# Leaving out TensorE's products of constants in its rests

## The edit

All products of constants are left out, at their five places in the program. Where the feed-forward stage begins, the wait for the bank into which they went is left out with them. Everything else stays: the same instructions in the same order, on every engine.

```diff
@@ block.tensor @@
-        def keep_clock(s, n):
-
-            b = open_bank(s)
-            for _ in range(n):
-                pe.matmul(bank(b)[:, 0:T], ident, iota, start=True, stop=True)
-
...
                 elif kind == "ln_back":
-                    if i == 0:
-                        keep_clock(s, 8 if a % 2 else 6)
                     for t in range(TB):
                         evacuated(("ln_turn", a, i // 2 * 2 + t))
...
-                if f["ln"] == 0 and lane is f["main"] and u == f["n"] - 1:
-                    for _ in range(3):
-                        pe.matmul(bank(4)[:, 0:T], ident, iota, start=True, stop=True)
-
             def tail():
...
         for n in range(3):
             walk(plans[n])
             if feeds[n]["routed"]:
-                spare = job_bank(("logits", n // 2, 0))
-                for _ in range(2):
-                    pe.matmul(bank(spare)[:, 0:T], ident, iota, start=True, stop=True)
                 evacuated(("rank", n // 2, 0))
-            if n == 1:
-                evacuated(("ln_turn", 2, 2))
-                for _ in range(5):
-                    pe.matmul(bank(job_bank(("ln_turn", 2, 2)))[:, 0:T], ident, iota, start=True, stop=True)
             for s in last_jobs[n]:
                 if feeds[n]["routed"] or job_bank(s) in (0, 1):
                     evacuated(s)
```

## The program it belongs to

```python
def reference(x, ...):
    # first block
    merged = sum(gates * branch_d)             # diff attention, retention, memory attention
    x = layer_norm(ALPHA * x + merged @ w_o)                       # norm 0
    x = layer_norm(ALPHA * x + hier_moe(x, ...))                   # norm 1, 16 experts
    # second block, layer 0 and layer 1
    x = layer_norm_2(ALPHA * x + (1 + g_m) * even_mixer(h, ...))   # norm 2
    x = layer_norm_2(ALPHA * x + (1 + g_f) * swiglu(h, ...))       # norm 3
    x = layer_norm_2(ALPHA * x + (1 + g_m) * spatial_gating_mixer(h, ...))  # norm 4
    return layer_norm_2(ALPHA * x + (1 + g_f) * moe_swiglu(h, ...))         # norm 5, 8 experts
```

## Baseline

| | before |
|---|---|
| time, median of 3 (lowest to highest) | 2109.17 us (2106.79 to 2110.43) |
| time of the profiled execution | 2109.06 us |
| its span | 2107.2 us |
| TensorE matmul busy | 2058.2 us, 98% |
| VectorE / ScalarE busy | 1747.1 us, 83% / 1395.8 us, 66% |
| granted TensorE clock, mean | 0.997 |
| chain that ended last | TensorE 82%, VectorE 9%, DMA 5%, ScalarE 2% |

### Its profile

The page is one execution under the profiler, slowest core; times in us unless marked ns, Lnnn a source line. Parts: engine busy times, 40 slices in busy tenths (PEclk is TensorE's granted clock), DMA queues, the critical chain, the costliest instruction groups (busy, mean ns, idle before and its releaser), DMA issues.

```text
span 2107.2 us, 27554 instructions
## 1 busy us (share of the span) xinstructions
PE 2058.2 (98%) x10972; PEld 1758.8 (83%) x10972; DVE 1747.1 (83%) x2186; ACT 1395.8 (66%) x1720; POOL 52.4 (2%) x72
## 2 busy tenths in 40 slices
PE   8999999999999989999999999999999999999997
PEld 7889999987888777888898888888888888888886
DVE  4786778779998766867767899999999999989898
ACT  4567355557777644543655787778777787878774
POOL 0000000000000000000000000000000000000000
PEclk9999999999999999999999999999999999999999
DMA  8854896669999941767617999999999999999994
GB/s 324 320 222 165 329 358 267 220 232 374 391 372 386 320 192 57 271 235 266 240 41 266 382 374 395 381 376 384 366 388 377 391 362 390 385 363 395 381 406 183
DMA packets 56796, 659.77 MB, mean 313 GB/s; under 512 B 6480, under 2 KB 7376, under 8 KB 15568
## 3 DMA queue, kind: packets, MB, share of 16 engines
q1 hardware_dynamic: 45520, 598.89, 72.9%
q0 software_dynamic: 9488, 52.96, 6.7%
q10 hardware_dynamic: 1648, 6.03, 0.8%
HBM read 646.31 MB, written 11.54 MB: 312 GB/s over the span
## 4 chain that ended last, share of the span: by engine, by line
PE 82%; DVE 9%; DMA 5%; ACT 2%; issue 1%; DVEq 0%; SPq 0%; ACTq 0%
PE psum L2724 54%; PE psum L2455 15%; DVE stage_lo L2124 5%; DMA ring<-w_in 3%; PE psum L2433 3%; PE psum L2906 1%; PE psum L2501 1%; PE psum L2373 1%; PE psum L2412 1%; DVE ring_split L1809 1%; DMA ring<-moe_w_gate_in 1%; DMA ring<-moe_w_down_in 1%; ACT stage_hi L1531 1%; DMA ring<-w_in_in 0%; DMA arena<-x_in 0%
## 5 line engine op out<-in xcount | busy, mean ns | idle before, releaser
L2124 DVE TENSOR_TENSOR stage_lo<-ring,stage_hi 128x1024 fp32r<-128x1024 f32 (+1 forms) x934 | 1094.2, 1216 | 96.4 <-ACT stage_hi L1531 84.9
L1531 ACT ACTIVATE stage_hi<-ring 128x1024 fp32r<-128x1024 f32 (+1 forms) x934 | 946.8, 1052 | 305.8 <-PE psum L2724 118.5
L2724 PE MATMUL psum<-stage_hi,x_hi 128*128 128x512 f32 (+1 forms) x1344 | 528.9, 394 | 5.5 <-DVE stage_lo L2124 4.6
L2724 PE MATMUL psum<-stage_hi,x_lo 128*128 128x512 f32 (+1 forms) x1344 | 521.1, 388 | 0.0
L2724 PE MATMUL psum<-stage_lo,x_hi 128*128 128x512 f32 (+1 forms) x1344 | 519.9, 387 | 0.0
L2724 PEld LDWEIGHTS psum<-stage_hi,x_hi 128*128 128x128 f32 x1344 | 252.5, 188 | 56.5 <-issue 4.9
L2724 PEld LDWEIGHTS psum<-stage_hi,x_lo 128*128 128x128 f32 x1344 | 252.3, 188 | 53.2
L2724 PEld LDWEIGHTS psum<-stage_lo,x_hi 128*128 128x128 f32 x1344 | 252.7, 188 | 49.1
L2455 PE MATMUL psum<-mixer_split 128*128 128x256 f32 x1392 | 268.9, 284 | 4.0 <-DVE mixer_split L1843 4.0
L2724 PE MATMUL psum<-stage_hi,h_hi 128*128 128x512 f32 x656 | 258.9, 395 | 4.6 <-DVE h_lo L2313 4.5
L2724 PE MATMUL psum<-stage_lo,h_hi 128*128 128x512 f32 x656 | 256.1, 390 | 0.0
(11 more groups left out here) (307 smaller groups left out, 1894.7 us busy)
## 6 DMA issues: line engine op xcount, KB each, us to landing
ring<-moe_w_gate_in SPq DMA_DIRECT2D x56, 2048.0 KB, 9.8
ring<-moe_w_up_in SPq DMA_DIRECT2D x56, 2048.0 KB, 9.8
ring<-moe_w_down_in SPq DMA_DIRECT2D x56, 2048.0 KB, 10.0
ring<-w_in SPq DMA_DIRECT2D x48, 2048.0 KB, 10.2
ring<-w_in_in SPq DMA_DIRECT2D x16, 2048.0 KB, 9.9
arena<-ada_w_in POOLq DMA_DIRECT2D x18, 1024.0 KB, 7.5
mixer_tiles<-ada_w_in POOLq DMA_DIRECT2D x16, 1024.0 KB, 7.4
ring<-ada_w_in SPq DMA_DIRECT2D x5, 2048.0 KB, 9.8
```

The source lines that it names most:

```text
L1531: act.activation(chunk_view(stage_hi, f, side, p, c), chunk_source(f, side, p, c), ACT.Copy)\
L2124: dve.tensor_tensor(chunk_view(stage_lo, f, side, p, c), chunk_source(f, side, p, c), chunk_view(stage_hi, f, side, p, c).bitcast(F32), AL ...
L2724: ins = pe.matmul(dst, a, b, start=start, stop=stop)
```

## Measured

Run time stayed within half a per cent, up by 0.37%.

The changed kernel took 2116.86 us (median of 13 executions, 2112.02 to 2121.77), the kernel before in the same comparison 2110.38 us (2106.79 to 2111.44): ratio 1.0037, 95% interval 1.0029 to 1.0046, slower by about 8 us by the ratio and by 6.5 us by the medians. The profiled execution took 2115.07 us, its span is 2112.2 us (2107.2 before), its mean granted clock 0.993 (0.997 before).

What follows compares the result with a forecast made beforehand. TensorE (98% busy) was taken to bound the kernel, but not where the change acts. Product time 0 us plus three to four clock falls, 3.5 x 1.7 us = 6 us, gave 2115.0 us, range 2109.0 to 2123.0.

Steps and rivals of the forecast that it cites:

- The products' own time is off the path, so that leaving out 16 us of TensorE time frees nothing.: At the norms and ahead of the feed-forward, TensorE waits for other engines; leaving out 38 products was put at 0 us.
- One fall costs 1.7 us, half of about 3.5 us at half clock.: Behind the rests, a clock fall to 1.2 GHz slows TensorE-paced work (transposes, logits, rank, gather) and so reaches the end: 1.7 us.
- Some may last two stretches: Where sparse transposes follow a rest, some clock falls may last two stretches; no separate size was given.
- side reading: At 1.2 GHz twelve products took 2.44 us; at full clock they would take about 1.3 us.
- Three to four falls, in the rests of 3 us and more; not ahead of the routed units.: Three to four falls in seven or so rests, 6 us; rests ahead of the routed units are under 2 us.
- The strongest other way: rests of 3 us are too short for the clock to fall.: With transposes around the rests, at most one fall; time within 0.2%, at 2110 us; chance of "same" 0.30.
- The fall at 747 in the kernel before shows what a long rest does.: Before sixteen products at 746.74, 2.65 us idle despite three products; clock then 1.2 GHz for about 3.5 us.
- nothing makes it really faster: For the whole kernel, the forecast saw nothing that would really shorten the time; chance of faster 0.03.

## Afterwards

### Why the prediction was right, and what it missed

The main cause of the measured loss is TensorE's clock. Without the products of constants it falls to 0.50 of full speed (1.2 GHz) behind five rests, at norms 0, 1, 2 and 4 and ahead of the feed-forward, and TensorE paces what follows. Between the same marks the five pieces grew by 1.64, 1.13, 1.32, 1.58 and 1.59 us, 7.26 us in all; the kernel became 6.5 us slower by the medians, 0.37% by the ratio. The kernel before, its first 17 and last 5 us aside, has two falls as well: one in the first routed stage's scatter, and one inside that stage, where every trace of this study has such a fall. With all products in place but 8 columns wide instead of 256, so that the instructions stayed and only their width changed, the kernel lost as much (ratio 1.0036), though its slow stretches stand in part at other places. The changed kernel's executions agree with it: the eight whose mean clock was 0.990 or less had spans of 2113.9 to 2119.4 us, the five at 0.992 or more 2109.2 to 2113.1 us.

**"The products' own time is off the path, so that leaving out 16 us of TensorE time frees nothing."** Right in substance. Norm 0's transposes wait for the normalized block with or without them: they begin 3.45 us after the norm's first transposes before and 3.44 us after. TensorE's busy time fell by 9.2 us and the span grew.

**"One fall costs 1.7 us, half of about 3.5 us at half clock."** Slightly high. A slow stretch is 3.4 us long in the changed kernel's trace, but where it begins before the rest ends, as at norm 2 by 0.6 us, its first part costs nothing. Measured were 1.1 to 1.6 us. The piece of norm 1 is the cheapest, since the wait for VectorE's split operand behind it shrank (1.16 to 0.68 us) and took up a part. "Some may last two stretches" didn't happen in this trace, but it did in others: with the norms' products alone left out, norm 4 had a slow stretch of 6.8 us and grew by 2.9 us. The forecast's side reading, that twelve products of the scatter would take about 1.3 us at full clock, was low: sixteen took 2.15 us at 1.00, so twelve take about 1.6.

**"Three to four falls, in the rests of 3 us and more; not ahead of the routed units."** In the profiled execution there were five, behind rests of 2.81 to 3.78 us, and none behind the two rests of 1.6 us ahead of the routed units. The second part isn't safe: with only the seven products around the routed stages left out, the trace has a fall behind the 1.59 us rest ahead of the second routed unit. 2115.0 us was forecast, 2116.86 us measured. That the sum came so near is in part luck. The five falls alone are 7.26 us and not 6; pieces that the forecast didn't hold (the start, the first routed stage, its scatter, the end) take 2.3 us off again in the trace; and the median execution is slower than the profiled one by 1.8 us that no trace explains.

**"The strongest other way: rests of 3 us are too short for the clock to fall."** It did not hold: at the norms and ahead of the feed-forward all five rests of that length had a fall in the profiled execution. A sixth, 3.13 us ahead of the scatter, had none, so the length alone doesn't decide.

**"The fall at 747 in the kernel before shows what a long rest does."** It did, but that rest held a gap of 2.65 us that no engine explains, and the prediction took it as a fixture. It isn't. It hangs on where TensorE's instructions stand in their stream. Counted over all matmul records from the start, it stands in front of the same one, the 4415th, in seven of the eight traces. In the five kernels with as many instructions up to there as before (four of them the same ones but for their width) that is behind the scatter's fourth product, and from the routed stage's last product to norm 1 it was 8.1 to 9.1 us. In the three with instructions left out ahead of it, the record comes later in the work, and that way was 5.7 to 6.9 us. The length of the gap isn't fixed (0.46 to 2.66 us); but in all seven traces the 4415th record starts 6.0 to 6.7 us after the routed stage's last product, whatever lies between. Work put in front of it is thus done in time that would be idle. In the changed kernel the record falls among the transposes behind the scatter and starts 7.15 us after that product, and no such gap is seen. This gave back 3.17 us at the first scatter; the last scatter got a gap of 1.86 us and a fall, and the end grew by 2.19 us. What places that second gap isn't shown: only this trace has it. Leaving out only the seven products around the routed stages made the kernel faster (ratio 0.9986), against the prediction's "nothing makes it really faster". With five products of 8 columns put ahead of the first routed unit, so that the count up to the scatter was that of before, the ratio was 1.0008. What fills such a gap wasn't found; instruction transfers run near it, but also where there is none.

The Trainium skill, "TensorE: Matmul & The Clock Gate", Part 1, says that the clock is at one of two levels, 1.2 GHz when the engine has been idle and 2.4 GHz when busy, and, as long as no more than two cores of a die are busy, at nothing between. The trace of this kernel, which runs on one core, agrees: products of 512 columns start 0.43 us apart at 0.50 and 0.23 us apart at 1.00. The same section puts a product of 512 columns at 0.427 us apart cold, which these rows confirm, and at 0.216 us warm, where the trace has 0.23 us; the measurement decides.

### What to carry to other kernels

A rest of about 3 us in front of work that TensorE paces cost 1.1 to 1.6 us more than the rest itself, once the clock fell behind it. Products of constants in the rest prevented that here at no cost of their own, since they end before the wait does; those of 256 columns did it and those of 8 columns did not. Look at the granted clock behind every rest before calling idle-time work useless. And when a few instructions are added or taken away, compare the gaps without a releaser in both traces before the difference is put down to the instructions. Here one such gap came to lie elsewhere in the work, and it was worth 2 to 3 us, as much as two falls.

### What the runs showed of the hardware that was not expected

- Six products of 8 columns (twelve records, each with a weight load of 128x128) did not hold the clock at norm 0, though the longest idle time there was 1.57 us: it was 0.50 from 438 to 440. Six of 256 columns held it at 1.00.
- Transposes alone were running when it came back: in the changed kernel TensorE ran nothing but sixteen transposes from 842.11, and the clock was at 1.00 again at 845.
- The clock can fall behind a rest of 1.59 us: with the seven products around the routed stages left out it did so at 1126.4, and in the changed kernel's trace, behind a rest of 1.59 us in front of the same gather, it did not.
- TensorE stands still in front of one fixed matmul record, the 4415th, in seven of eight traces, with no semaphore behind it. The idle time is 0.46 to 2.66 us, shorter the longer the scatter's work in front of it runs, and the record starts 6.0 to 6.7 us after the stage's last product.
